# First FFN: the two SwiGLU multiplies of each pair move from GpSimd to VectorE

## The chip, the cores and the metric

The kernel runs on one Trainium2 chip, with the same program on all 8 cores. Each core computes the full output of the encoder for 64 of the 512 tokens, and it recomputes what it needs of its neighbours. No core waits for another one. The metric is the device time of the slowest core, in microseconds.

## The reference

Two layers with a norm in front of each part. The first layer has the combined mixer (latent attention and dilated attention), the second has neighbourhood attention on the token grid. Each layer ends with a SwiGLU FFN, and the trunk ends with a norm. What is changed here lies in the FFN of the first layer, and that is

```
h = h + (silu(n @ w_gate) * (n @ w_up)) @ w_down      # n = rmsnorm(h), 1024 -> 2816 -> 1024
```

The kernel multiplies the sums with the inverse norm after the matmul. For one block of hidden columns, with g and u the raw gate and up sums and r the inverse norm per token, it computes silu(g * r) * r * u. So the silu is followed by two multiplies: by r, and by the up sum u. These two are the subject.

## The kernel before

**Slots.** One list of slots (line 64) orders all engines. A slot stands for one chunk of weights, here 1024 columns of 128 rows, 512 KB. Each engine has a loop over the slots and issues in slot s what belongs to it, so the order of the instructions on each engine is fixed by this list. The first FFN has 44 chunks u0 (gate and up) and then 22 chunks d0 (down). After that come 24 chunks c (the second layer's projections), 8 of oo, and the second FFN with 44 u1 and 22 d1.

**Pairs.** Four u0 chunks make one pair q of hidden blocks: chunks 4q and 4q+1 give the two gate blocks, 4q+2 and 4q+3 the two up blocks. Each chunk takes 8 steps on TensorE (line 505, `pair_product`), and each step is a matmul with the high part of the weights on 368 columns (L508) and one with the low part on 184 columns (L509). A core has 184 tokens in this stage, so a pair's tiles (gated, hid, by_low) are 128 partitions by 2 x 184.

**Weights are split.** A landed chunk is split into a high part by ScalarE (`split`, line 868, a copy at L866) and a low part by VectorE (`split`, line 1141, a subtract at L1139, out w_lo or wf_lo). TensorE waits for the low part (line 671). There are four pairs of buffers for these parts: the chunks 0 and 1 of each four lie in w_hi/w_lo, the chunks 2 and 3 in wf_hi/wf_lo. The split of chunk c is issued in slot c-2, and it waits for chunk c-4 to be used.

**What follows a pair's matmuls**, in the order of the data:
1. ScalarE copies the low half of the gate sums (`gate_lows`, L866, by_low).
2. VectorE adds it (L1252) and multiplies by r (L1254): `gate`, in slot 4q+2.
3. ScalarE applies Silu in place (L937), in slot 4q+3.
4. GpSimd multiplies gated by r (L1554), in slot 4q+3.
5. ScalarE copies the low half of the up sums (`up_lows`), and VectorE adds it (`up`, L1261), in slot 4q+4.
6. GpSimd multiplies hid by gated (L1559), in slot 4q+4.
7. ScalarE makes the high part of h (`hidden_high`, L866, h), in slot 4q+5, ahead of the weight split and gate_lows of slot 4q+6.
8. VectorE makes the low part of h (`hidden_low`, L1139, h), in slot 4q+6. The down product then waits for h, two blocks at a time (line 753).

In every slot, ScalarE's and VectorE's weight split stands ahead of the FFN work of that slot. Beside the pair's two multiplies, GpSimd has in this stage four subtractions that prepare the bias table of the second layer (L1564, 128 x 368 each, at u0 chunks 22, 26, 30 and 34) and one memset. They wait for the tables bt and cm, which ScalarE's queue loads (L1091, L1092).

**Loads.** SyncE's queue issues the weight loads in chunk order. Each load waits until its place in the raw buffers is free (line 450); for most chunks this is when VectorE has made the low part of the place's former chunk.

Of the kernel before, what the change touches and what calls it, by code (L numbers as in the profile page):

```python
# [207 lines left out]
def build(nc, xT, gains, consts, tabK, tabA, tabB, tabBq, lnc, cmask, bias, fin_rows, streams, out):  # L208
    ctx = ExitStack()
    with ctx:  # L210
# [3 lines left out]
        def allocate(stack, name, shape, dt=F32):  # L214
            return stack.enter_context(nc.sbuf_tensor(name, shape, dt))

        def sb(name, shape, dt=F32):
            return allocate(ctx, name, shape, dt)
# [51 lines left out]
        rms_b = sb("rms_b", [P, W])  # L270
# [36 lines left out]
        with ffn0:  # L307
# [4 lines left out]
            gated = allocate(ffn0, "gated", [P, 2, W])  # L312
            hid = allocate(ffn0, "hid", [P, 2, W])
# [53 lines left out]
        def pair_at(s, lag):  # L367

            q, r = divmod(s - lag - C0, 3)
            return q if r == 0 and 0 <= q < 8 else None  # L370
# [5 lines left out]
        def past(s, lag=1):  # L376

            return (SLOTS[s - lag] if s >= lag else None) or ("", -1)

        def ffn_pair(s, lag, part):  # L380

            phase, i = past(s, lag)
            return i // 4 if phase == "u0" and i % 4 == part else None
# [11 lines left out]
        def twice(ap):  # L395
            return ap.unsqueeze(1).to_broadcast([ap.shape[0], 2, ap.shape[1]])
# [736 lines left out]
        def _(dve):  # L1133
            tt, sub, mul, add = nc.vector.tensor_tensor, ALU.subtract, ALU.mult, ALU.add
# [11 lines left out]
            def inverse(dst, name):  # L1146
                dve.wait_ge(root_done, ROOT_AT[name])
                nc.vector.reciprocal(dst, dst).then_inc(rms_done, 1)
# [97 lines left out]
            def gate(q):  # L1246

                dve.wait_ge(gate_low_done, q + 1)
                if q:
                    dve.wait_ge(hid_done, q)  # L1250
                b = 4 * (q % 2)
                tt(gated[:], ps[:, b:b + 2, 0:W], by_low[:], add).then_inc(gate_sum, 1)  # L1252
                dve.wait_ge(gate_sum, q + 1)
                tt(gated[:], gated[:], twice(rms_b[:]), mul).then_inc(gate_done, 1)  # L1254

            def up(q):
                dve.wait_ge(up_low_done, q + 1)
                if q:
                    dve.wait_ge(h_done, q)
                b = 4 * (q % 2) + 2  # L1260
                tt(hid[:], ps[:, b:b + 2, 0:W], by_low[:], add).then_inc(up_done, 1)  # L1261

            def hidden_low(q):
                dve.wait_ge(h_high, q + 1)
                low(h[:, 2 * q:2 * q + 2, 1, :], hid[:], h[:, 2 * q:2 * q + 2, 0, :]).then_inc(h_done, 1)
# [77 lines left out]
            for s in range(NS):  # L1343
                phase, i = past(s)
# [5 lines left out]
                q = pair_at(s, 10)  # L1350
# [8 lines left out]
                q = pair_at(s, 5)  # L1359
# [58 lines left out]
                if phase == "u0" and i % 4 == 1:  # L1418
                    if i == 1:
                        inverse(rms_b[:], "f0")  # L1420
                        dve.wait_ge(rms_done, ROOT_AT["f0"])
                    gate(i // 4)
                if phase == "u0" and i % 4 == 3:
                    up(i // 4)
                if ffn_pair(s, 3, 3) is not None:
# [5 lines left out]
                q = pair_at(s, 1)  # L1431
                if q:
                    keys_c(q)
                q = pair_at(s, 2)
                if q == 0:
                    keys_c(q)
                q = pair_at(s, 3)
# [3 lines left out]
                q = pair_at(s, 4)  # L1441
# [33 lines left out]
        @block.gpsimd  # L1475
        def _(pool):
            tt, sub, mul, add = nc.gpsimd.tensor_tensor, ALU.subtract, ALU.mult, ALU.add

            def low(out, full, high):
                return tt(out, full, high.bitcast(F32), sub)  # L1480

            def normalise(t, pu, n):
                pool.wait_ge(rden_done, t + 1)
                tt(pu, pu, rden[:, t:t + 1].to_broadcast([P, n]), mul).then_inc(norm_done, 1)  # L1484

            def residual(name, j):

                n = ("f0", "od").index(name)
                pool.wait_ge(sqb_done, 4 * n + j + 1)
                if j:  # L1490
                    if j > 1:
                        pool.wait_ge(acc_done, 3 * n + j - 1)
                    tt(sq_b[:, 0, :], sq_b[:, 0, :], sq_b[:, j, :], add).then_inc(acc_done, 1)

            def own_scaled(j):

                pool.wait_ge(res_done, 4 + j + 1)
                g = GAIN["od"] + 2 * j
                tt(xo[:, 2 * j:2 * j + 2, :], x[:, 2 * j:2 * j + 2, 0:NQ], gain[:, g:g + 2].unsqueeze(2).to_broadcast([P, 2, NQ]),
                   mul).then_inc(xo_done, 1)  # L1500

            nc.gpsimd.memset(qA[:], 0.0).then_inc(zero_done, 1)
            pool.wait_ge(gain_landed, 16)
            for j in range(4):
                g = GAIN["ev"] + 2 * j
                pool.wait_ge(x_landed[X_PART[2 * j]], 16)
                pool.wait_ge(x_landed[X_PART[2 * j + 1]], 16)
                tt(xq[:, 2 * j:2 * j + 2, :], x_all[:, 2 * j:2 * j + 2, 0:W],
                   gain[:, g:g + 2].unsqueeze(2).to_broadcast([P, 2, W]), mul).then_inc(xq_done, 1)
            for j in range(4):  # L1510
                pool.wait_ge(sq_act, j + 1)
                pool.wait_ge(sq_dve, j + 1)
                tt(sq[:, 2 * j, :], sq[:, 2 * j, :], sq[:, 2 * j + 1, :], add).then_inc(sq_added, 1)

            pool.wait_ge(tK_landed, 16)
            pool.wait_ge(rms_done, 1)
            tt(tK[0:2 * ROPE, :], tK[0:2 * ROPE, :], rms[0:2 * ROPE, :], mul).then_inc(tab_done, 1)
            pool.wait_ge(tB_landed, 16)
            tt(tBk[:], tBk[:], twice(rms[:]), mul).then_inc(tab_done, 1)
            pool.wait_ge(tBq_landed, 16)  # L1520
            tt(tBq[:], tBq[:], twice(rms[:, 0:W]), mul).then_inc(tab_done, 1)
            pool.wait_ge(tA_landed, 16)
            pool.wait_ge(tM_landed, 16)
            for s in range(NS):
                phase, i = past(s)
                t = tile_at(s, 1)
                if t is not None:
                    normalise(t, p[:, t % 4, :], S)
                q = pair_at(s, 5)
                if q is not None:  # L1530
                    normalise(NT + q, pC[:, q % 2, :], W)
                if past(s) == ("vB", 3):
                    pool.wait_ge(cn_hi_done, 1)
                    low(cn_kv_lo[:], c_kv[:], cn_kv_hi[:]).then_inc(cn_lo_done, 1)
                if past(s) == ("vB", 5):
                    pool.wait_ge(kpe_act, 1)
                    pool.wait_ge(cn_q_done, 2)
                    pool.wait_ge(cn_lo_done, 1)
                    nc.gpsimd.memset(qB[:], 0.0).then_inc(zero_done, 1)
                if phase == "B" and i % 4 == 1:  # L1540
                    n = 2 * (i // 4)
                    pool.wait_ge(swap_done, n + 1)
                    tt(sw[:], sw[:], tBk[:, 1, :], mul).then_inc(ropeB_mul, 1)
                if phase == "B" and i % 4 == 3:
                    pool.wait_ge(swap_done, 2 * (i // 4) + 2)
                    tt(sw[:, 0:W], sw[:, 0:W], tBq[:, 1, :], mul).then_inc(ropeB_mul, 1)
                for name, j, bank in residual_groups(s):
                    if name == "od":
                        own_scaled(j)
                    residual(name, j)  # L1550
                if ffn_pair(s, 2, 1) is not None:
                    q = ffn_pair(s, 2, 1)
                    pool.wait_ge(silu_done, q + 1)
                    tt(gated[:], gated[:], twice(rms_b[:]), mul).then_inc(srms_done, 1)  # L1554
                if phase == "u0" and i % 4 == 3:
                    q = i // 4
                    pool.wait_ge(up_done, q + 1)
                    pool.wait_ge(srms_done, q + 1)
                    tt(hid[:], hid[:], gated[:], mul).then_inc(hid_done, 1)  # L1559
                if phase == "u0" and i in (22, 26, 30, 34):  # L1560
                    pool.wait_ge(bias_landed, 16)
                    pool.wait_ge(cmask_landed, 16)
                    b = bt[:, (i - 22) // 2:(i - 22) // 2 + 2, :]
                    tt(b, twice(cm[:]), b, sub).then_inc(bt_done, 1)  # L1564
                if past(s) == ("u0", 38):
                    nc.gpsimd.memset(qC[:], 0.0).then_inc(zero_done, 1)
# [144 lines left out]
```

## Time and profile before

| what | value |
|---|---|
| median of 3 runs | 488.08 us (488.04 to 489.86) |
| profiled execution, its own time | 488.55 us |
| its span (core 0, the slowest) | 486.8 us |
| spans of the cores | 482.8 to 486.8 us |
| PE busy | 447.7 us (92%) |
| DVE busy | 266.7 us (55%) |
| ACT busy | 222.3 us (46%) |
| POOL busy | 112.0 us (23%) |

Engines are PE (TensorE matmuls), PEld (its weight loads), DVE (VectorE), ACT (ScalarE), POOL (GpSimd) and SP (SyncE). A busy share is a mean over stages with different limits, so it does not say what bounds a stage. The rows further down are of the first FFN. In a row of the timeline the bracket at the end holds the idle time ahead of the instruction and what ended it. A time is in us from the start of the span.

### The profile page before, as it was taken

The numbers are of one execution on the slowest core, as the hardware profiler recorded it, in microseconds if no ns is written. First come the engines' busy times: TensorE is split into PE (matmuls) and PEld (weight loads), VectorE is DVE, ScalarE is ACT, GpSimd is POOL, SyncE is SP. The second block draws the span as 40 slices with busy tenths as digits, with TensorE's granted clock in tenths as the row PEclk, the third lists the DMA queues.
The fourth block names the chain that finished last, engine by engine and source line by source line (L and its number), as shares of the span: only waits on it lengthen the run. The fifth ranks groups of instructions, "written<-read, shape, count | busy, mean of one in ns | idle before, by whom it ended". The sixth has DMA issues, their size and how long they took to land.

```text
span 486.8 us, 7339 instructions; the slowest of 8 cores (482.8 to 486.8 us)
## 1 busy us (share of the span) xinstructions
PE 447.7 (92%) x2750; PEld 354.5 (73%) x2750; DVE 266.7 (55%) x424; ACT 222.3 (46%) x401; POOL 112.0 (23%) x95
## 2 busy tenths in 40 slices
PE   2897999899989969999999996999989999899994
PEld 1685877667668959999999896999888895333431
DVE  1778446565553185667886776465666762311100
ACT  3623456556564266455644654454465553311201
POOL 1642103333443021333465432011100000000000
PEclk9997999999999988999999998999999999999998
DMA  8974213120153779999877667877579997999991
GB/s 214 328 211 111 70 45 114 44 65 2 44 158 103 244 237 326 322 348 313 249 220 208 218 205 207 283 217 261 172 234 330 344 356 240 315 344 349 316 343 50
DMA packets 33602, 106.61 MB, mean 219 GB/s; under 512 B 3936, under 2 KB 5728, under 8 KB 33568
## 3 DMA queue, kind: packets, MB, share of 16 engines
q1 hardware_dynamic: 32832, 104.85, 67.6%
q10 hardware_dynamic: 736, 1.31, 1.0%
q8 instruction: 22, 0.36, 0.3%
q14 instruction: 12, 0.10, 0.1%
HBM read 105.88 MB, written 0.26 MB: 218 GB/s over the span
## 4 chain that ended last, share of the span: by engine, by line
PE 63%; DVE 12%; issue 10%; ACT 6%; POOL 5%; DMA 2%; ACTq 0%; SPq 0%; DVEq 0%; POOLq 0%
PE ps L508 13%; PE ps L664 12%; PE ps L509 6%; DVE w_lo L1139 5%; PE ps L501 4%; PE ps L502 4%; PE ps L503 4%; PE ps L733 3%; POOL hid L1559 3%; ACT w_hi L866 2%; PE ps L570 2%; PE ps L562 2%; DMA x_all<-in_xT 2%; PE ps L589 2%; PE ps L770 2%
## 5 line engine op out<-in xcount | busy, mean ns | idle before, releaser
L508 PE MATMUL ps<-xb,w_hi 128*128 128x368 f32 x240 | 74.5, 376 | 6.7 <-DVE xb L1243 3.1
L508 PE MATMUL ps<-xb,wf_hi 128*128 128x368 f32 x240 | 69.5, 361 | 0.5 <-DVE xb L1243 0.5
L509 PE MATMUL ps<-xb,w_lo 128*128 128x184 f32 x240 | 60.4, 252 | 0.0
L509 PE MATMUL ps<-xb,wf_lo 128*128 128x184 f32 x240 | 59.2, 247 | 0.0
L508 PEld LDWEIGHTS ps<-xb,w_hi 128*128 128x128 f32 x240 | 46.6, 194 | 11.8 <-DVE w_lo L1139 7.4
L1139 DVE TENSOR_TENSOR w_lo<-w_raw,w_hi 128x512 fp32r<-128x512 f32 (+2 forms) x37 | 37.1, 1009 | 23.4 <-ACT w_hi L866 23.3
L509 PEld LDWEIGHTS ps<-xb,w_lo 128*128 128x128 f32 x240 | 47.4, 198 | 0.0
L509 PEld LDWEIGHTS ps<-xb,wf_lo 128*128 128x128 f32 x240 | 45.9, 191 | 0.0
L508 PEld LDWEIGHTS ps<-xb,wf_hi 128*128 128x128 f32 x240 | 45.1, 188 | 0.7 <-DVE xb L1243 0.7
L1139 DVE TENSOR_TENSOR w_lo<-w_early,w_hi 128x1024 fp32r<-128x1024 f32 x21 | 25.6, 1223 | 20.2 <-ACT w_hi L866 20.2
L1139 DVE TENSOR_TENSOR wf_lo<-w_early,wf_hi 128x1024 fp32r<-128x1024 f32 x22 | 32.2, 1471 | 8.0 <-ACT wf_hi L866 8.0
L1484 POOL TENSOR_TENSOR p<-p,small 128x512 f32<-128x512 f32 x24 | 25.7, 1079 | 44.0 <-DVE small L1164 44.0
L866 ACT ACTIVATE w_hi<-w_raw 128x512 fp32r<-128x512 f32 (+2 forms) x37 | 27.0, 739 | 16.4 <-PE ps L503 7.5
L501 PE MATMUL ps<-xn_hi,w_hi 128*128 128x512 f32 (+1 forms) x48 | 23.0, 479 | 10.1 <-DVE xn_lo L1331 10.1
L1554 POOL TENSOR_TENSOR gated<-gated,rms_b 128x368 f32<-128x368 f32 x11 | 19.3, 1750 | 55.8 <-ACT gated L937 55.8
L508 PE MATMUL ps<-h,wf_hi 128*128 128x368 f32 x80 | 26.0, 391 | 4.1 <-DVE h L1139 3.9
L508 PE MATMUL ps<-h,w_hi 128*128 128x368 f32 x96 | 27.9, 361 | 0.6 <-DVE w_lo L1139 0.3
L866 ACT ACTIVATE wf_hi<-w_early 128x1024 fp32r<-128x1024 f32 x22 | 22.9, 1048 | 6.4 <-PE ps L509 6.4
L509 PE MATMUL ps<-h,w_lo 128*128 128x184 f32 x96 | 23.8, 248 | 0.0
L1559 POOL TENSOR_TENSOR hid<-hid,gated 128x368 f32<-128x368 f32 x11 | 21.0, 1913 | 11.3 <-DVE hid L1261 11.3
L733 PEld LDWEIGHTS ps<-o,w_raw 128*128 128x128 f32 x128 | 20.1, 190 | 3.9 <-issue 3.9
L733 PE MATMUL ps<-o,w_raw 128*128 128x184 f32 x128 | 21.4, 320 | 1.3 <-issue 0.7
(267 smaller groups left out, 1028.4 us busy)
## 6 DMA issues: line engine op xcount, KB each, us to landing
w_early<-in_w_u SPq DMA_DIRECT2D x36, 512.0 KB, 13.3
w_early<-in_w_d SPq DMA_DIRECT2D x24, 512.0 KB, 11.5
w_raw<-in_w_u SPq DMA_DIRECT2D x19, 512.0 KB, 6.3
w_early<-in_w_c SPq DMA_DIRECT2D x12, 512.0 KB, 6.4
w_raw<-in_w_d SPq DMA_DIRECT2D x11, 512.0 KB, 5.3
w_late<-in_w_u SPq DMA_DIRECT2D x10, 512.0 KB, 16.9
w_raw<-in_w_B SPq DMA_DIRECT2D x16, 256.0 KB, 2.7
w_raw<-in_w_eo SPq DMA_DIRECT2D x8, 512.0 KB, 4.7
```

The costliest lines, as they stand in the source:

```text
L501: mm(dst, lhs[0], rhs[0], start=first, stop=False, **kw)
L502: mm(dst, lhs[0], rhs[1], start=False, stop=False, **kw)
L503: return mm(dst, lhs[1], rhs[0], start=False, stop=final, **kw)
L508: mm(halves(dst[:, 0:2 * n], n), lhs[0], pair, start=first, stop=False, skip_group_check=True)
L509: return mm(dst[:, 0:n], lhs[1], pair[:, 0, :], start=False, stop=final, skip_group_check=True)
L664: mm(ps[0:NQ, bank, 0:n], lhs, w[:, 0:n], start=first, stop=final)
L733: last = mm(ps[:, m // 2, (m % 2) * W:(m % 2 + 1) * W], raw_tile(c, j), o[:, k, :], start=(k == 0 and m % 2 == 0), stop=(k == 7), skip_gro ...
L866: return nc.scalar.activation(out, in_, ACT.Copy, scale=scale)
L1139: return tt(out, full, high.bitcast(F32), sub)
L1484: tt(pu, pu, rden[:, t:t + 1].to_broadcast([P, n]), mul).then_inc(norm_done, 1)
L1554: tt(gated[:], gated[:], twice(rms_b[:]), mul).then_inc(srms_done, 1)
L1559: tt(hid[:], hid[:], gated[:], mul).then_inc(hid_done, 1)
```

## The change

The two multiplies leave GpSimd's program and enter VectorE's. The multiply by r becomes `gate_scaled`, in the same slot as before (4q+3), behind VectorE's weight split of that slot. The multiply by the up sum stands inside `up`, right behind VectorE's add, in slot 4q+4. Both wait for the same semaphores as before, and raise the same ones. Tiles, shapes and types stay. GpSimd's other work in the stage stays too, in its order.

```diff
+            def gate_scaled(q):
+                dve.wait_ge(silu_done, q + 1)
+                tt(gated[:], gated[:], twice(rms_b[:]), mul).then_inc(srms_done, 1)
+
             def up(q):
                 dve.wait_ge(up_low_done, q + 1)
                 if q:
                     dve.wait_ge(h_done, q)
                 b = 4 * (q % 2) + 2
                 tt(hid[:], ps[:, b:b + 2, 0:W], by_low[:], add).then_inc(up_done, 1)
+                dve.wait_ge(up_done, q + 1)
+                dve.wait_ge(srms_done, q + 1)
+                tt(hid[:], hid[:], gated[:], mul).then_inc(hid_done, 1)
...
                     gate(i // 4)
+                if ffn_pair(s, 2, 1) is not None:
+                    gate_scaled(ffn_pair(s, 2, 1))
                 if phase == "u0" and i % 4 == 3:
                     up(i // 4)
...
-                if ffn_pair(s, 2, 1) is not None:
-                    q = ffn_pair(s, 2, 1)
-                    pool.wait_ge(silu_done, q + 1)
-                    tt(gated[:], gated[:], twice(rms_b[:]), mul).then_inc(srms_done, 1)
-                if phase == "u0" and i % 4 == 3:
-                    q = i // 4
-                    pool.wait_ge(up_done, q + 1)
-                    pool.wait_ge(srms_done, q + 1)
-                    tt(hid[:], hid[:], gated[:], mul).then_inc(hid_done, 1)
```

## Rows read from the trace of the kernel before

**Rows 1.** Waits, longest first: who waited for whom, us, times, longest.
```profile
ACT h L866 <- POOL hid L1559: 35.2, 11, 3.5
```

**Rows 2.** Timeline of TensorE's weight loads: start, us, instruction, idle before.
```profile
239.84 0.19 PEld L508 LDWEIGHTS ps<-xb,w_hi 128*128 128x128 f32 x1 [0.36 <-DVE w_lo L1139]
242.45 0.19 PEld L508 LDWEIGHTS ps<-xb,w_hi 128*128 128x128 f32 x1 [0.35 <-DVE w_lo L1139]
...
289.68 0.19 PEld L508 LDWEIGHTS ps<-h,w_hi 128*128 128x128 f32 x1 [0.35 <-DVE w_lo L1139]
292.30 0.19 PEld L508 LDWEIGHTS ps<-h,w_hi 128*128 128x128 f32 x1 [0.35 <-DVE w_lo L1139]
```

**Rows 3.** Timeline of TensorE's matmuls: the first step of four chunks or stretches.
```profile
192.04 0.35 PE L508 MATMUL ps<-xb,w_hi 128*128 128x368 f32 x1
...
196.51 0.36 PE L508 MATMUL ps<-xb,wf_hi 128*128 128x368 f32 x1
...
299.81 0.67 PE L508 MATMUL ps<-h,wf_hi 128*128 128x368 f32 x1 [3.92 <-DVE h L1139]
...
306.16 0.43 PE L508 MATMUL ps<-h,w_hi 128*128 128x368 f32 x1
```

**Rows 4.** Timeline of VectorE over one pair of the first FFN.
```profile
229.99 0.53 DVE L1252 TENSOR_TENSOR gated<-ps,by_low 128x368 f32<-128x368 f32 x1
230.56 0.54 DVE L1254 TENSOR_TENSOR gated<-gated,rms_b 128x368 f32<-128x368 f32 x1
...
231.48 1.22 DVE L1139 TENSOR_TENSOR w_lo<-w_early,w_hi 128x1024 fp32r<-128x1024 f32 x1
232.63 1.98 DVE L1139 TENSOR_TENSOR wf_lo<-w_raw,wf_hi 128x1024 fp32r<-128x1024 f32 x1
234.53 0.53 DVE L1261 TENSOR_TENSOR hid<-ps,by_low 128x368 f32<-128x368 f32 x1
...
238.56 1.23 DVE L1139 TENSOR_TENSOR w_lo<-w_raw,w_hi 128x1024 fp32r<-128x1024 f32 x1 [2.36 <-ACT w_hi L866]
239.70 0.53 DVE L1252 TENSOR_TENSOR gated<-ps,by_low 128x368 f32<-128x368 f32 x1
```

**Rows 5.** Timeline of ScalarE over the same pair.
```profile
231.14 0.51 ACT L937 ACTIVATE gated<-gated 128x368 f32<-128x368 f32 x1 [1.01 <-DVE gated L1254]
...
232.50 0.46 ACT L866 ACTIVATE by_low<-ps 128x368 f32<-128x368 f32 x1
...
237.06 0.51 ACT L866 ACTIVATE h<-hid 128x368 fp32r<-128x368 f32 x1 [3.15 <-POOL hid L1559]
237.48 1.04 ACT L866 ACTIVATE w_hi<-w_raw 128x1024 fp32r<-128x1024 f32 x1
```

**Rows 6.** Timeline of GpSimd: this pair's two multiplies, and a table subtraction.
```profile
231.73 1.80 POOL L1554 TENSOR_TENSOR gated<-gated,rms_b 128x368 f32<-128x368 f32 x1 [4.40 <-ACT gated L937]
235.14 1.89 POOL L1559 TENSOR_TENSOR hid<-hid,gated 128x368 f32<-128x368 f32 x1 [1.61 <-DVE hid L1261]
...
243.20 1.96 POOL L1564 TENSOR_TENSOR bt<-cm,bt 128x368 f32<-128x368 f32 x1
```

**Rows 7.** Stretch: length, busy (count) PE PEld DVE ACT POOL, PEclk, DMA share, GB/s.
```profile
299.80:306.30 6.50, 6.49 (x25) 6.49 (x26) 2.32 (x2) 1.06 (x1) 0.00 (x0) 0.50 0.77 187
```

**Rows 8.** Load of the mask table: its issue, and KB and median us to landing.
```profile
191.09 0.46 ACTq L1092 DMA_DIRECT2D cm<-in_cmask  x1
...
cm<-in_cmask ACTq DMA_DIRECT2D x1, 92.0 KB, 11.0
```

**Rows 9.** Two later stretches, columns as in rows 7.
```profile
298.10:350.00 51.90, 49.28 (x324) 48.39 (x324) 31.04 (x37) 23.10 (x31) 3.56 (x6) 0.93 0.76 242
...
376.00:384.00 8.00, 8.00 (x71) 7.38 (x71) 5.03 (x13) 4.83 (x12) 0.99 (x2) 1.00 1.00 340
```

**Rows 10.** Core 1: its span and clock, and its stop in front of the down product.
```profile
core 1: 484.0 us, clock 0.981
...
298.64 0.28 PEld L508 LDWEIGHTS ps<-h,wf_hi 128*128 128x128 f32 x1 [4.14 <-DVE h L1139]
```

## The prediction

> **What bounds the kernel now.** I read the page's busy shares first. TensorE is busy 92% of the span, so only stretches in which it stands still, or runs at a lower clock, can be gained. The list of waits comes next: ScalarE's copy that makes the high part of h waited 35.2 us for GpSimd's multiply, 11 times [rows 1]. By itself this costs nothing, since ScalarE is not the bound. The timeline of the weight loads shows where it reaches TensorE. From chunk 9 of the first FFN to the second chunk of the down product, TensorE stands still ahead of the first two chunks of each four, for 0.35 us each time (0.68 us ahead of one of them in four pairs), always for w_lo [rows 2]. Then it stands 3.92 us inside the third down chunk, for the last pair's h [rows 3], and after this stop it runs at a granted clock of 0.50, its lower level of 1.2 GHz, for 6.35 us [rows 7].
>
> The length of a pair tells who sets the pace. Two chunks without a stall take 196.51 - 192.04 = 4.47 us [rows 3], so four take 8.94, a chunk 2.24 and a step 0.28. But VectorE's gate add comes every 239.70 - 229.99 = 9.71 us [rows 4]. The pace is set by a ring that does not contain TensorE at all. From the gate add (time 0) it goes over VectorE's queue to the up add at 4.54, to GpSimd's multiply from 5.15 to 7.04 [rows 6], to ScalarE's h at 7.07 and the weight split behind it at 7.49 [rows 5], to w_lo at 8.57 and back to the gate add at 9.71 [rows 4]. TensorE follows and waits for each first w_lo.
>
> **The change part by part.**
>
> *The multiply by the up sum.* It leaves the ring as 1.96 us (end of the up add at 235.07, end of GpSimd's at 237.03; 235.14 + 1.89) and enters it as one VectorE multiply. The same operation on the same tiles is L1254, 0.54 us [rows 4]. From below, nothing can be less than zero; from above, GpSimd's own 1.89. I take 0.54, as it is the same engine, shape and type.
>
> *The multiply by r.* It was beside the ring, but not free. The wf_lo split that ran against it took 1.98 us, and the next instruction started 1.90 behind it, where the w_lo split just before it has 1.15 [rows 4]. It ended 1.08 us after GpSimd's multiply did (231.73 + 1.80 = 233.53) [rows 6], so it stood still until then. So 0.75 goes, and 0.54 comes, since VectorE now makes this multiply itself. Its new wait, for silu, stands ahead of the wf_lo splits and the up add. It costs nothing as long as silu ends (231.14 + 0.51 = 231.65) [rows 5] before the w_lo split ahead of the multiply does (232.63) [rows 4]: cover of 0.98 us.
>
> *The new ring.* Gate add 0; gate multiply 0.57; w_lo split 1.49 to 2.64; multiply by r to 3.18; wf_lo split 1.15, to 4.33; up add 0.57 (the distance from an add to the multiply that waits for it), to 4.90; multiply to 5.44; ScalarE's h and split, 238.56 - 237.06 = 1.50 with 0.03 of hand-over, to 6.97; w_lo 1.14, to 8.11. VectorE's other wf_lo split ends at 5.44 + 1.15 = 6.59, in time. So the ring takes 8.11 us instead of 9.71, and TensorE needs 8.94. The bound changes: TensorE sets the pace, with 0.83 us of slack per pair, and the stalls for w_lo vanish. Once it does, ScalarE and VectorE work closer behind TensorE and the splits are some microseconds ahead.
>
> *Gain in the up part.* 40 chunks from chunk 4 (192.04) to the first down chunk (289.68) take 97.64 us; 40 x 2.24 = 89.60. Gain 8.04. The next down chunk comes 292.30 - 289.68 = 2.62 later [rows 2] instead of 2.24: gain 0.38.
>
> *The stop for the last pair.* Let T be the start of the first down chunk. Low up sums T+0.5; add T+1.1; multiply T+1.64; h T+2.1. ScalarE's split of the down chunk that follows waits for TensorE at T+2.24, takes 1.08 (237.48 to 238.56), and w_lo 1.14, to T+4.46; the low part of h, a multiply's length, T+5.0. TensorE needs it four steps into the third chunk, T + 2 x 2.24 + 4 x 0.28 = T+5.6. The stop is gone, by 0.6 us. Gain 3.92.
>
> *The clock.* Without a stop there is nothing in front of which the clock falls: in the first FFN before it the granted clock is full, with stalls of 0.35 to 0.68. From 299.81 to 306.16 there are 12 steps, 6.35 us, and at 0.28 they take 3.36. Gain 2.99. If some short stop remains and the clock still falls, this and part of the 3.92 is lost.
>
> *The table subtractions.* GpSimd's queue holds little but these now, so all four move forward to when the mask has landed, about 191.09 + 11.0 = 202 [rows 8], instead of one per pair behind a multiply. There they run back to back for some 8 us at 1.96 each [rows 6], against VectorE's splits. The wf_lo row gives 0.75 us of standing still for one of them, 3.0 us for the four, spread over nearly two pairs; the most is their whole length, 7.8 us. Against this stand two slacks of 0.83 and the 1.35 us by which the first pair's last multiply is shorter, 3.0 us together. Cost between 0 and 4.8 us; I take 0, by the wf_lo row, which is the only one with such a meeting in full.
> The Trainium skill, page "SBUF — State Buffer", section "SBUF: two separate sides", has a rule on this that speaks against the change in this one place: a VectorE instruction with two SBUF inputs and a GpSimd instruction take a shared port as an exclusive lock, and the later one stands until the other has ended. The wf_lo row agrees. How it would go here to the letter is the second rival below; by it the sum is up to 4.8 us smaller, by the row it is not.
>
> *Sum.* 8.04 + 0.38 + 3.92 + 2.99 = 15.3 us. All later stages start from TensorE's progress, so they move forward as a whole. Against the profiled execution's own time: 488.55 - 15.3 = 473.2 us; its time was 0.5 above the median of the runs, so 473.0 is the forecast. The slowest core need not stay the same: core 1 has the same stalls and a stop of 4.14 [rows 10], and without any gain of clock it ends at 484.0 - 12.3 = 471.7 of span, against core 0's 486.8 - 15.3 = 471.5. This agrees.
>
> **The rivals.**
>
> *The last pair's stop stays in part.* Its slack is only 0.6 us. If it is late by 1 us and the clock falls all the same, 8.04 + 0.38 + 2.9 = 11.3 is gained: 477 us. For it: the clock costs more than the stop. Against it: stalls of 0.68 did not lower the clock.
>
> *The four subtractions hold the splits for their whole length.* They meet VectorE's queue one after the other between 202 and 210, and each holds one split for 1.96 us: 7.8 less the 3.0 of slack, 4.8 us of stalls, 478 us. For it: now nothing separates them on GpSimd's queue. Against it: 1.96 is their length with splits beside them, and only 0.75 of the 1.80 of such an instruction stood against the split [rows 4, 6].
>
> *The gain is given back to the DMAs.* The later stages run at a DMA share of 1.00 and 340 GB/s [rows 9]. If the weights of the down product or the projections came too late, the gain would end there. In the down stage 242 x 51.9 = 12.6 MB move [rows 9]; with 1.7 us of stop and 2.99 of clock less it is 47.2 us, 266 GB/s, below the 340. The saturated stretch begins only when the down product has ended, so it moves along. If half of the gain were lost: 481 us.
>
> *VectorE's multiplies cost as much as GpSimd's, and VectorE becomes the bound (slower).* The place is VectorE's queue in a pair. With 1.80 and 1.89 instead of 0.54 each, the ring is 8.11 + 1.26 + 1.35 = 10.72 us, 1.0 above now, over nine pairs 9 us: 497 us, the stop unchanged. It decides from 1.34 us per multiply, where the ring passes 9.71. For it: all splits and now the whole FFN work are on one engine. Against it: L1254's 0.54 stands 11 times.
>
> *It does not do what it says:* another wait keeps the pair at 9.7 us, and only the last stop is shortened. Then 2 to 7 us are gained, some 484 us. Against it: the ring has no other member that is longer.
>
> **How the numbers follow.** The forecast 0.66; last stop stays 0.12; subtractions 0.06; DMAs 0.05; another wait 0.06; VectorE slower 0.03; 0.02 for no difference from something unforeseen. The range holds the forecast with its unknowns (0.5 below for the multiplies' hand-overs and 1.5 for clock luck at other places, and above the rivals of the last stop and of the subtractions): 470.5 to 479. A measurement of this kernel tells about 0.5% (2.4 us) from no change: faster 0.94, same 0.03, slower 0.03.
>
> **What would show it.** Right: gate adds every 8.94 us; no idle time on the weight loads for w_lo in the up part; the wf_lo split near 1.22 us in late pairs, longer only near 202 to 212; no stop in the third down chunk and full clock over 290 to 340; the subtractions in one block near 202. Wrong: a pair longer than 9 us, a multiply of over 1 us on VectorE, a granted clock of 0.50 in the down part, or waits of TensorE or ScalarE for a landing in the down part or the projections.

## The result

The changed kernel takes 474.03 us (median of 8 runs, 473.23 to 474.92) against 488.86 us of the kernel before in 8 runs beside it. The ratio is 0.9702, with a 95% interval of 0.9686 to 0.9717. The profiled execution took 473.19 us, and its slowest core is core 5 with a span of 471.4 us. The forecast was 473.0 in a range of 470.5 to 479.0.

The page of the changed kernel, its line of busy time and the chain by engine:

```profile
span 471.4 us, 7339 instructions; the slowest of 8 cores (469.8 to 471.4 us)
...
PE 438.5 (93%) x2750; PEld 349.7 (74%) x2750; DVE 274.4 (58%) x446; ACT 225.7 (48%) x401; POOL 69.3 (15%) x73
...
PE 74%; DVE 10%; ACT 6%; issue 4%; DMA 2%; POOL 1%; SPq 1%; ACTq 1%; DVEq 0%
```

VectorE has 22 instructions more and only 7.7 us more of busy time (266.7 before). GpSimd has lost 42.7 us of busy time (112.0 before), about half of which was waiting: its 22 multiplies had 40.3 us, and at the 0.99 us that one of them takes when it meets nothing (last_pool, below) they would have 21.8, an estimate.

VectorE over one late pair of the changed kernel, core 5 (start, us, instruction, idle before), the counterpart of [rows 4]:

```profile
269.18 0.54 DVE L1252 TENSOR_TENSOR gated<-ps,by_low 128x368 f32<-128x368 f32 x1 [0.37 <-ACT by_low L866]
...
271.80 0.54 DVE L1258 TENSOR_TENSOR gated<-gated,rms_b 128x368 f32<-128x368 f32 x1
272.25 1.22 DVE L1139 TENSOR_TENSOR wf_lo<-w_raw,wf_hi 128x1024 fp32r<-128x1024 f32 x1
273.66 0.54 DVE L1265 TENSOR_TENSOR hid<-ps,by_low 128x368 f32<-128x368 f32 x1 [0.19 <-ACT by_low L866]
274.23 0.54 DVE L1268 TENSOR_TENSOR hid<-hid,gated 128x368 f32<-128x368 f32 x1
274.69 1.22 DVE L1139 TENSOR_TENSOR wf_lo<-w_raw,wf_hi 128x1024 fp32r<-128x1024 f32 x1
...
278.14 0.54 DVE L1252 TENSOR_TENSOR gated<-ps,by_low 128x368 f32<-128x368 f32 x1 [0.37 <-ACT by_low L866]
```

The gate adds are 8.96 us apart. The wf_lo split is back at 1.22 us. What VectorE waits for now is `by_low`, and ScalarE in its turn made that copy only when TensorE (`PE ps L509`) had finished the chunk:

```profile
268.67 0.48 ACT L866 ACTIVATE by_low<-ps 128x368 f32<-128x368 f32 x1 [1.11 <-PE ps L509]
```

TensorE sets the pace.

TensorE's weight loads on the same core, all rows with idle time between 190 and 305 us, the counterpart of [rows 2]:

```profile
204.76 0.19 PEld L508 LDWEIGHTS ps<-xb,wf_hi 128*128 128x128 f32 x1 [0.80 <-DVE wf_lo L1139]
207.91 0.19 PEld L508 LDWEIGHTS ps<-xb,wf_hi 128*128 128x128 f32 x1 [0.90 <-DVE wf_lo L1139]
300.14 0.19 PEld L508 LDWEIGHTS ps<-h,w_hi 128*128 128x128 f32 x1 [0.40 <-DVE w_lo L1139]
```

GpSimd in that stretch (x4: the four subtractions in one row, back to back):

```profile
201.19 5.59 POOL L1564 TENSOR_TENSOR bt<-cm,bt 128x368 f32<-128x368 f32 x4 [20.95 <-DMA cm<-in_cmask]
```

The nineteen stalls for w_lo are gone, and so is the stop in the third down chunk. Two new stalls of together 1.7 us stand beside the four table subtractions. The third row belongs to the down product, where the kernel before has the same one.

In the comparisons below, one die or both ran at a lower clock in most executions of every kernel, so there I compare the spans of the four cores of an undisturbed die (cores 0 to 3 or 4 to 7, median granted clock above 0.975): their median, averaged over the runs in which that die was undisturbed.

### The profile page after: what moved, and what is told of

Its sections match the earlier page's. It is cut to its first block, busy times and chain, and to the rows that moved or that the text cites. A ratio compares the mean times of both kernels' runs of the same rounds, so it can differ in the third digit from the quotient of the medians.

```text
span 471.4 us, 7339 instructions; the slowest of 8 cores (469.8 to 471.4 us)
## 1 busy us (share of the span) xinstructions
PE 438.5 (93%) x2750; PEld 349.7 (74%) x2750; DVE 274.4 (58%) x446; ACT 225.7 (48%) x401; POOL 69.3 (15%) x73
## 4 chain that ended last, share of the span: by engine, by line
PE 74%; DVE 10%; ACT 6%; issue 4%; DMA 2%; POOL 1%; SPq 1%; ACTq 1%; DVEq 0%
PE ps L508 22%; PE ps L664 13%; PE ps L509 10%; PE ps L733 3%; DVE w_lo L1139 3%; PE ps L501 3%; PE ps L502 3%; PE ps L503 3%; PE ps L570 2%; DMA x_all<-in_xT 2%; PE ps L562 2%; PE ps L589 2%; PE ps L770 2%; PE ps L723 2%; ACT w_hi L866 1%
## 5 line engine op out<-in xcount | busy, mean ns | idle before, releaser
L508 PE MATMUL ps<-xb,w_hi 128*128 128x368 f32 x240 | 72.5, 370 | 2.8 <-DVE xb L1243 2.8
L509 PE MATMUL ps<-xb,w_lo 128*128 128x184 f32 x240 | 60.6, 253 | 0.0
L509 PE MATMUL ps<-xb,wf_lo 128*128 128x184 f32 x240 | 59.2, 247 | 0.0
L509 PEld LDWEIGHTS ps<-xb,w_lo 128*128 128x128 f32 x240 | 47.5, 198 | 0.0
L509 PEld LDWEIGHTS ps<-xb,wf_lo 128*128 128x128 f32 x240 | 45.9, 191 | 0.0
L1139 DVE TENSOR_TENSOR wf_lo<-w_early,wf_hi 128x1024 fp32r<-128x1024 f32 x22 | 28.2, 1292 | 4.5 <-ACT wf_hi L866 4.5
L509 PE MATMUL ps<-h,w_lo 128*128 128x184 f32 x96 | 23.8, 248 | 0.0
L866 ACT ACTIVATE w_hi<-w_early 128x1024 fp32r<-128x1024 f32 x21 | 22.0, 1053 | 2.7 <-PE ps L509 2.2
L508 PE MATMUL ps<-h,wf_hi 128*128 128x368 f32 x80 | 22.9, 358 | 0.2 <-DVE wf_lo L1139 0.2
L501 PEld LDWEIGHTS ps<-xn_hi,w_hi 128*128 128x128 f32 (+1 forms) x48 | 9.3, 193 | 17.6 <-issue 12.9
```

Source lines behind the costliest of these rows:

```text
L501: mm(dst, lhs[0], rhs[0], start=first, stop=False, **kw)
L508: mm(halves(dst[:, 0:2 * n], n), lhs[0], pair, start=first, stop=False, skip_group_check=True)
L509: return mm(dst[:, 0:n], lhs[1], pair[:, 0, :], start=False, stop=final, skip_group_check=True)
L866: return nc.scalar.activation(out, in_, ACT.Copy, scale=scale)
```

## The experiments

The theory is the ring of the prediction: the multiply by the up sum is in it, GpSimd's length for it was the price, and without it TensorE sets the pace. The main rival is contention: what counts is that GpSimd's instructions hold up VectorE's splits, and the gain comes from the other multiply. The expectations are in times; the time of the changed kernel lies 3 to 4 us above such a span (474.0 against 470.3 and 470.9 on its two dies). The spans, with the die, the number of runs and their standard deviation:

| kernel | span, us (die, runs) | deviation, us |
|---|---|---|
| before | 485.1 (die 1, 9) | 0.8 |
| changed | 470.8 (die 1, 7) | 0.4 |
| spread | 470.1 (die 1, 10) | 0.7 |
| up_only | 470.3 (die 1, 5) | 0.7 |
| r_only | 479.7 (die 1, 5) | 1.1 |
| last_only | 481.6 (die 0, 2), 482.6 (die 1, 2) | |
| last_pool | 470.9 (die 0, 5) | 0.5 |
| extra1 | 472.2 (die 0, 4) | 0.7 |

The last three ran on another chip, where the kernel before had 485.0 (die 0, 2 runs) and 485.3 (die 1, 4 runs). In its first timing the changed kernel had 470.3 on die 0 and 470.9 on die 1 (9 runs). Extra3 and the last two runs had no such die and are told below.

### after_again: the changed kernel beside the others

No edit against the changed kernel.

> The changed kernel itself, to stand beside the others on one chip. Expected 474 us, a ratio of 0.970 to the kernel before, a pair of the first FFN every 8.96 us, and two short stalls of TensorE (together 1.7 us on the weight loads) at 204 to 208 us.

It has 470.8 against 485.1 us, 14.3 less, on the undisturbed die. That is the gain of the result again (a ratio of 0.970 of the spans). The times go by the other die here, and they miss the expectation: 481.97 against 492.68 us, a ratio of 0.978. The late pairs take 8.96 us on all eight cores. The stalls at 204 to 208 us are smaller than expected: 0.79, 0.31 and 0.22 us on three cores and none on five.

### up_only: only the multiply by the up sum moves

Against the changed kernel:

```diff
-                if ffn_pair(s, 2, 1) is not None:
-                    gate_scaled(ffn_pair(s, 2, 1))
...
+                if ffn_pair(s, 2, 1) is not None:
+                    q = ffn_pair(s, 2, 1)
+                    pool.wait_ge(silu_done, q + 1)
+                    tt(gated[:], gated[:], twice(rms_b[:]), mul).then_inc(srms_done, 1)
```

> Only the multiply by the up sum is on VectorE; GpSimd keeps the multiply by the inverse norm. Theory (a ring through VectorE, GpSimd and ScalarE set the pace, and this multiply stood in it with 1.96 us): the ring is 8.11 - 0.54 + 0.75 = 8.3 us, below TensorE's 8.96, so all of the gain is there: 474 us, or 472.8 since the table subtractions stay one per pair behind GpSimd's multiply. The wf_lo split beside GpSimd's multiply still takes 1.98 us. Rival (what counted was GpSimd holding up VectorE's splits, 0.75 us per pair): most of the stalls stay, over 480 us.

All of the gain is there: 470.3 us. GpSimd in the catching-up pairs and in one with a table subtraction, core 5:

```profile
208.43 1.81 POOL L1561 TENSOR_TENSOR gated<-gated,rms_b 128x368 f32<-128x368 f32 x1 [6.51 <-ACT gated L937]
216.76 1.80 POOL L1561 TENSOR_TENSOR gated<-gated,rms_b 128x368 f32<-128x368 f32 x1 [6.51 <-ACT gated L937]
...
235.27 1.96 POOL L1566 TENSOR_TENSOR bt<-cm,bt 128x368 f32<-128x368 f32 x1
```

The ring takes 216.76 - 208.43 = 8.33 us, where 8.3 was worked out, and TensorE needs 8.96. GpSimd's multiply by r still holds up a VectorE split in each pair, and it costs nothing. So it was not this hold on VectorE that cost the gain in the kernel before. It was the second multiply, in its place in the ring. How much of that multiply's own 1.89 us was a wait for VectorE is seen in last_pool below.

### r_only: only the multiply by the inverse norm moves

Against the changed kernel:

```diff
-                dve.wait_ge(up_done, q + 1)
-                dve.wait_ge(srms_done, q + 1)
-                tt(hid[:], hid[:], gated[:], mul).then_inc(hid_done, 1)
...
+                if phase == "u0" and i % 4 == 3:
+                    q = i // 4
+                    pool.wait_ge(up_done, q + 1)
+                    pool.wait_ge(srms_done, q + 1)
+                    tt(hid[:], hid[:], gated[:], mul).then_inc(hid_done, 1)
```

> Only the multiply by the inverse norm is on VectorE; GpSimd keeps the multiply by the up sum. Theory (ring): 9.71 - 0.75 + 0.46 = 9.4 us, TensorE still waits each pair, the last pair's stop is 3.3 to 3.9 us and the clock still falls behind it: 3 to 4 us gained, 485 us. Rival (contention on the splits is what counted): most of the gain is here, 476 us or less.

The kernel has 479.7 us, 5.4 less than before; the ratio of its times to those of the kernel before is 0.9883 (0.9862 to 0.9905). VectorE on core 5:

```profile
264.14 1.23 DVE L1139 TENSOR_TENSOR w_lo<-w_early,w_hi 128x1024 fp32r<-128x1024 f32 x1 [2.36 <-ACT w_hi L866]
265.28 0.53 DVE L1252 TENSOR_TENSOR gated<-ps,by_low 128x368 f32<-128x368 f32 x1
...
273.51 1.23 DVE L1139 TENSOR_TENSOR w_lo<-w_early,w_hi 128x1024 fp32r<-128x1024 f32 x1 [2.37 <-ACT w_hi L866]
274.65 0.53 DVE L1252 TENSOR_TENSOR gated<-ps,by_low 128x368 f32<-128x368 f32 x1
```

GpSimd, then ScalarE, in the second of these pairs:

```profile
270.09 1.89 POOL L1561 TENSOR_TENSOR hid<-hid,gated 128x368 f32<-128x368 f32 x1 [6.54 <-DVE hid L1265]
```

```profile
272.02 0.51 ACT L866 ACTIVATE h<-hid 128x368 fp32r<-128x368 f32 x1 [2.83 <-POOL hid L1561]
```

The pair takes 9.37 us (265.28 to 274.65), as the ring says (9.4). VectorE idles 2.36 us for ScalarE, which waits for GpSimd. TensorE waits once per pair, and the stop in the third down chunk is still 3.82 us. I had summed the gain too low (3 to 4 us), because I left out that the pairs with a table subtraction also come down from 10.03 to 9.37: there the subtraction stood between GpSimd's two multiplies (the one at 243.20 in [rows 6] has the next multiply by the up sum behind it, at 245.11), and now it comes behind the second one. The rival, most of the gain here, falls.

### extra1 and extra3: more multiplies in the ring

Against the changed kernel:

```diff
+                dve.wait_ge(acc_done, 3)
+                for e in range(3, 3 - 3, -1):
+                    tt(sq_b[:, e, :].rearrange("p (a w) -> p a w", w=W), hid[:], gated[:], mul)
                 tt(hid[:], hid[:], gated[:], mul).then_inc(hid_done, 1)
```

This is extra3; in extra1 the loop runs once. The added wait is for GpSimd's last use of `sq_b`, which lies before this stage. The result of these multiplies is not used.

> The changed kernel, and in each pair one more multiply of hid by gated on VectorE between the up add and the multiply, into a tile that nobody reads. Ring theory: 0.83 us of slack, one more costs 0.46 to 0.54, so pairs stay at 8.96 us and the time is within 0.8 us of the changed kernel's. Rival (VectorE had no slack left): a pair is 0.5 longer, 4 to 5 us more.

> The changed kernel with three such extra multiplies per pair. Ring theory: 7.98 (the ring as now measured) + 3 x 0.46 to 0.54 = 9.4 to 9.6 us per pair, 0.5 above TensorE's 8.96, stalls for w_lo are back, 4 to 5 us over the up part, plus a stop of about 1 us and perhaps the clock (3) in the third down chunk: 479 to 482. Rival (only VectorE's busy time counts): its work is 7.5 us per pair, with 1.4 to 1.6 more 8.9 to 9.1: 474 to 475.

With one more, no late pair has a stall, and a pair stays at TensorE's length; while VectorE catches up, the gate adds come every 8.44 us, which is 7.98 and one multiply of 0.46. The kernel has 472.2 us, against 470.3 to 470.9 for the changed one: 1.3 to 1.9 us more, which I had put at under 0.8. The stalls beside the table subtractions have grown, to 0.7 to 2.5 us by core, 1.8 as a mean, where the changed kernel's profile has 0.4. With three more, VectorE on core 5 in two late pairs:

```profile
269.31 0.53 DVE L1252 TENSOR_TENSOR gated<-ps,by_low 128x368 f32<-128x368 f32 x1
...
274.08 1.45 DVE L1270 TENSOR_TENSOR sq_b<-hid,gated 128x368 f32<-128x368 f32 x3
...
277.51 1.23 DVE L1139 TENSOR_TENSOR w_lo<-w_early,w_hi 128x1024 fp32r<-128x1024 f32 x1 [0.39 <-ACT w_hi L866]
278.65 0.53 DVE L1252 TENSOR_TENSOR gated<-ps,by_low 128x368 f32<-128x368 f32 x1
```

The pair is 9.34 us (269.31 to 278.65). The changed kernel's ring was 7.98 us while it caught up (gate adds at 208.92 and 216.90), and 7.98 + 3 x 0.45 = 9.33. On core 5 TensorE has two stalls of together 3.1 us beside the table subtractions, and from 258 us on one per pair; on core 7 they come in every pair from 218 us on. The stop is back with 3.5 us on all cores. The cores with the highest clocks (0.979 and 0.978) have spans of 481.7 and 481.0 us, which fits the ring (479 to 482) and not the rival that only busy time counts (474 to 475). By these lengths the changed kernel has room for two such multiplies per pair, (8.96 - 7.98) / 0.45 = 2.2, and a third is paid; two were not run.

### last_only and last_pool: the last pair by itself

Last_only makes both multiplies on VectorE for the last pair alone and leaves the other ten on GpSimd; last_pool is the reverse, with `==` and `!=` exchanged. Last_only against the kernel before:

```diff
...
+                if q == FP - 1:
+                    dve.wait_ge(up_done, q + 1)
+                    dve.wait_ge(srms_done, q + 1)
+                    tt(hid[:], hid[:], gated[:], mul).then_inc(hid_done, 1)
...
+                if ffn_pair(s, 2, 1) is not None and ffn_pair(s, 2, 1) == FP - 1:
+                    gate_scaled(ffn_pair(s, 2, 1))
...
-                if ffn_pair(s, 2, 1) is not None:
+                if ffn_pair(s, 2, 1) is not None and ffn_pair(s, 2, 1) != FP - 1:
...
-                if phase == "u0" and i % 4 == 3:
+                if phase == "u0" and i % 4 == 3 and i // 4 != FP - 1:
```

> The kernel before, with both multiplies on VectorE for the last pair alone. The stalls of the up part stay (pair 9.7 to 10.0 us). The stop in the third down chunk was 3.92 us. Theory (sum of the prediction): the chain of the last pair is shorter by 1.96 - 0.54 = 1.4 us and by 0.75 - 0.46 = 0.3, so a stop of 2.2 us stays, and the clock still falls behind it: 1.7 us gained, 486.5. Rival (such a short stop leaves the clock alone): 3 more, 483.5.

> The changed kernel, with both multiplies back on GpSimd for the last pair alone. The last pair's chain is T+0.5, add T+1.1, GpSimd 1.9 to T+3.1 or, if it waits for a split of VectorE, to T+3.6, h T+4.0, split T+5.1, w_lo T+6.3, low part T+6.8, against the T+5.6 at which TensorE needs it: a stop of 0.7 to 1.3 us. Theory A: the clock falls to 0.5 behind it as it did behind the stop of 3.92, and the time is 3 to 4.5 us above the changed kernel's (477.5). Theory B: a stop of about 1 us does not lower the clock: 1 us above (475).

In last_only the stop is 2.46 us on TensorE's weight loads, where 2.2 was worked out and 4.15 stood before. The kernel has 481.6 and 482.6 us by the two dies, 2.7 to 3.4 less than before, and not 1.7. Most of the rest comes from the clock. The stretch from 296 to 310 us of the kernel before on cores 0 and 1, and under it that of last_only on cores 0 and 1 (columns as in [rows 7]; PEclk is the third last number):

```profile
296.00:310.00 14.00, 10.19 (x51) 10.19 (x52) 5.26 (x5) 4.52 (x5) 0.56 (x1) 0.76 0.84 243
296.00:310.00 14.00, 11.36 (x71) 11.36 (x71) 6.48 (x8) 4.56 (x6) 0.40 (x1) 0.88 0.91 298
```

```profile
296.00:310.00 14.00, 11.76 (x84) 11.54 (x84) 8.64 (x11) 4.81 (x6) 0.24 (x1) 1.00 0.83 254
296.00:310.00 14.00, 13.87 (x88) 13.65 (x87) 6.34 (x9) 5.55 (x8) 0.40 (x1) 0.88 0.90 321
```

Behind the stop of the kernel before, cores 0 and 6 have 0.76 in this stretch and the other six 0.88. Behind the shorter stop, cores 0 and 3 have 1.00 and the other six 0.88. Neither of my two theories is right for all cores.

In last_pool no core has a stop, and the kernel has 470.9 us. I had worked out a stop of 0.7 to 1.3. Its two shortest executions took 474.7 and 474.8 us, near the 475 of theory B, but that is luck: theory B had a stop in it. VectorE around that pair, core 0, and under it all that GpSimd does there:

```profile
277.37 1.75 DVE L1139 TENSOR_TENSOR wf_lo<-w_top,wf_hi 128x1024 fp32r<-128x1024 f32 x1 [0.17 <-ACT wf_hi L866]
279.04 0.53 DVE L1265 TENSOR_TENSOR hid<-ps,by_low 128x368 f32<-128x368 f32 x1
279.91 1.80 DVE L1139 TENSOR_TENSOR wf_lo<-w_raw,wf_hi 128x1024 fp32r<-128x1024 f32 x1 [0.35 <-ACT wf_hi L866]
```

```profile
276.23 1.79 POOL L1564 TENSOR_TENSOR gated<-gated,rms_b 128x368 f32<-128x368 f32 x1 [69.30 <-ACT gated L937]
279.64 0.99 POOL L1569 TENSOR_TENSOR hid<-hid,gated 128x368 f32<-128x368 f32 x1 [1.62 <-DVE hid L1265]
```

Here GpSimd's multiply takes 0.99 us and not 1.89. It starts at 279.64, when VectorE is idle, and now VectorE's split stands: 1.80 us instead of 1.22. In the kernel before, the split came first (234.98 against 235.14 of [rows 6]), since ScalarE had its part ready long before, and GpSimd stood:

```profile
234.98 1.21 DVE L1139 TENSOR_TENSOR wf_lo<-w_raw,wf_hi 128x1024 fp32r<-128x1024 f32 x1
```

So of the 1.96 us that GpSimd's multiply had in the ring, about 0.9 were waiting for VectorE's split. Without them the ring would be 9.71 - 0.90 = 8.8 us, already under TensorE's 8.96. That is an estimate: in no run does GpSimd's multiply start first in every pair, so whether a changed order alone would have given the gain is open. The Trainium skill, page "SBUF — State Buffer", section "SBUF: two separate sides", says that whichever of the two starts first keeps the shared port for its whole instruction. The trace agrees, with 0.99 and 1.80 in one order and 1.89 and 1.21 in the other.

### spread and spread_2: the table subtractions one per pair

Against the changed kernel; the added wait lets each subtraction start only behind the up sum of its pair:

```diff
                 if phase == "u0" and i in (22, 26, 30, 34):
+                    pool.wait_ge(up_done, i // 4 + 1)
                     pool.wait_ge(bias_landed, 16)
```

> The changed kernel, but each of GpSimd's four table subtractions also waits until VectorE has made the up sum of its pair (pairs 5 to 8), so they are spread over four pairs as in the kernel before. Theory: in the changed kernel the four run back to back at 201 to 207 us, each takes 0.75 us or so of a VectorE instruction beside it, and this alone makes the two stalls in front of chunks 10 and 11. Then the stalls go, the late pairs keep 8.96 us (0.83 us of slack against 0.75 of standing still), and the time is 1.2 us less than the changed kernel's: 472.8. Rival: the stalls are the lag of the first pairs (ScalarE's queue issues DMAs for 2.2 us at 194 us). Then they stay, with less than half of the length gone, and the time is 474. Third: in late pairs the subtraction costs more than the slack, the pairs 5 to 8 take 9.1 us or more, and nothing is gained.

Core 5 of the run spread, GpSimd's first two subtractions, and under them VectorE in the first of these pairs:

```profile
234.91 1.33 POOL L1565 TENSOR_TENSOR bt<-cm,bt 128x368 f32<-128x368 f32 x1 [56.56 <-DVE hid L1265]
243.87 1.34 POOL L1565 TENSOR_TENSOR bt<-cm,bt 128x368 f32<-128x368 f32 x1 [7.63 <-DVE hid L1265]
```

```profile
235.32 2.00 DVE L1139 TENSOR_TENSOR wf_lo<-w_top,wf_hi 128x1024 fp32r<-128x1024 f32 x1
237.25 1.21 DVE L1139 TENSOR_TENSOR w_lo<-w_raw,w_hi 128x1024 fp32r<-128x1024 f32 x1
```

This core has no stall in the up part. Each subtraction still holds one split (2.00 us), and the pair is 8.96 us all the same (234.91 to 243.87). So late pairs have room for one. On the undisturbed die the kernel has 470.1 us against 470.8 of the changed one, 0.7 less where 1.2 was expected, with deviations of 0.7 and 0.4. The stalls differ from core to core and from one execution to the next. In the changed kernel's first profile only core 5 had the whole 1.7 us; cores 6 and 0 had 1.1 and 0.3, and five had none. Its profile in after_again has 0.8 at most, and that in after_3 none. In the profiles with one subtraction per pair (up_only, spread and spread_2, 24 cores) there is a single stall of 0.36 us, and it stands for w_lo at 201.8 us, beside no subtraction. So the block of subtractions makes the larger stalls, where the first pairs run late as well.

> The kernel of the run spread once more, since its time was 0.7 us below the changed kernel's by the undisturbed cores and the spread of either was as large. Theory: 0.7 to 1.2 us less than the changed kernel beside it (473.0 against 474.0), no stall at 200 to 210 us on most cores. Rival: the difference was chance, and the two medians lie within 0.3 us.

> The changed kernel itself, beside the run above on the same chip: 474 us, a ratio of 0.970 to the kernel before.

Spread_2 has 488.63 and after_3 489.53 us, medians of 8 runs each, with ranges that overlap (486.48 to 491.66; 487.44 to 515.93). Both sessions have the spread kernel ahead, by 0.7 and 0.9 us. That it is faster than both other kernels by half a microsecond to one is likely by the traces, but not shown by the times.

After_3 missed its expectation by far. Against 496.0 us of the kernel before in the same session the ratio is 0.9861 (0.9826 to 0.9896), not 0.970. The granted clock of most cores was 0.93 to 0.96 there, in both kernels; the spans fell by 11 us on die 0 and by 6 on die 1. So the 3% of the result is the gain at a mean granted clock of about 0.98, and at lower clocks these runs show less. Why is not worked out here.

## Why the prediction was right, and where it was not

**What set the pace.** Right, and borne out by five kernels: a ring through VectorE, GpSimd and ScalarE. Its lengths were worked out as 8.11, 8.3 and 9.4 us for the change and its two halves, and measured as 7.98, 8.33 and 9.37; with one and three more multiplies they are 8.44 and 9.34. The multiply by the up sum alone brings the ring under TensorE's 8.96. What the prediction did not see is that about half of that multiply's 1.89 us was itself a wait for VectorE (last_pool).

**The multiply's cost.** I took 0.54 from L1254. The instruction has 0.54 in the profile, but the next independent one starts 0.45 behind it (271.80 to 272.25), and this is what a place in the queue costs. It makes 0.09 of the 0.13 us by which the new ring is shorter than forecast.

**The up part.** The forecast was 40 x 2.24 = 89.6 us from chunk 4 to the first down chunk. Core 5 took from 190.58 to 281.90, 91.32 us: 89.6 and the 1.7 of new stalls. Each core against itself in the kernel before, the gain of this term was 6.1 us on core 5 and 7.6 to 8.0 on the five cores without new stalls, where 8.04 was forecast.

**The table subtractions.** This is the step that was mis-sized. I had bounded it by 0 and 4.8 us and taken 0; it measured 1.7 us on the slowest core and 0.4 as a mean of all eight. The four took 5.6 us together, not 8, and began at 201.19, near the 202 worked out. VectorE on core 5 beside them:

```profile
201.47 1.32 DVE L1258 TENSOR_TENSOR gated<-gated,rms_b 128x368 f32<-128x368 f32 x1
202.71 2.00 DVE L1139 TENSOR_TENSOR wf_lo<-w_early,wf_hi 128x1024 fp32r<-128x1024 f32 x1
...
205.19 0.74 DVE L1268 TENSOR_TENSOR hid<-hid,gated 128x368 f32<-128x368 f32 x1
205.86 2.00 DVE L1139 TENSOR_TENSOR wf_lo<-w_early,wf_hi 128x1024 fp32r<-128x1024 f32 x1
```

In late pairs these have 0.54, 1.22, 0.54 and 1.22 us, so VectorE was held for 2.5 us, less than the 3.0 of the prediction. Not this price was wrong, but the 3.0 us of slack set against it: 1.7 of the 2.5 reached TensorE. One per late pair the subtractions cost nothing (spread); back to back near 202 they cost up to 1.7. The same step made extra1 1.3 to 1.9 us slower where I had put 0.8 at most. My zero gave the first pairs credit for slack that they had not yet. Why they had so little is only argued: ScalarE's queue spends 2.2 us on two DMA issues at 194.28, so its splits, and VectorE's behind them, had little lead when the subtractions came. The rival by which each holds a split for its whole length (4.8) was too high.

**The last stop.** Right: gone on all eight cores. The low part of h ended at 286.64 + 0.53 = 287.17 on core 5, 5.3 us behind T (281.90), where 5.0 was forecast and 5.6 was the limit. The rival of a stop that stays in part did not come true, and last_pool shows that even GpSimd's multiplies would have made it here.

**The clock.** The direction was right: no core has less than 1.00 between 296 and 310 us. The size was right for the core from which I took it and too large for most others. On core 0 the slow stretch had cost 2.99 us; six of eight cores had half of it, 0.88 against 0.76 over the same 14 us. The forecast was for the slowest core, which was one of the two. For core 1 the prediction reckoned with no gain of clock and a longer stop. Its slow stretch had half the length of core 0's, and its stop was the same: the 4.14 of [rows 10] is a row of the weight loads, where core 0 has 4.15, and the 3.92 is a row of the matmuls. Its span fell by 13.1 us, not 12.3. Added up for the mean of the cores, 8.04 - 0.4 + 0.38 + 3.92 + 1.9 (the mean of two times 2.99 and six times 1.5, an estimate from the clocks) = 13.8 us; the mean of the eight spans fell by 13.7 (484.35 to 470.66). The slowest span fell by 15.4, because the two cores with the longest slow stretch had been the slowest, and now nothing sets them apart.

**How close the number came** is in part luck. The spans of the single cores fell by 12.0 (core 4) to 16.0 us (core 0), and the 15.3 of the sum was worked out for core 0. Core 5, which is now the slowest, fell by 12.8, with 1.7 us of stalls that the sum did not have. The miss in the stalls and the shorter slow stretches of most cores do not show in the time, since the time goes by one core before and by another one after. (The sum itself gives 472.7 us for the median of the runs; the 473.0 of the forecast is that, rounded up.)

**The DMAs.** Right: on core 5 no wait for a landing appeared in the down part or the projections, and all later stages moved forward as a whole. Over 290 to 340 us of core 5 the DMAs moved 246 GB/s, against the 266 that I had worked out as needed and the 340 that they reach later.

**The slower rival**, VectorE as the bound, was decided at 1.34 us per multiply. They cost 0.45 in the queue. Extra3 shows that the limit is real: with 1.35 us more per pair the stalls, the stop and some 10 us are back.

## What to carry to other kernels

When several engines take turns on one item, look for the ring: follow one round over all queues until it comes back to its first instruction, and compare its length with what the bounding engine needs for the same work. An instruction counts for its place in the ring, not for its busy time. Here 1.4 us less in a ring of 9.7 (up_only) gave 3% of the kernel, though both engines of the trade were busy under 60%. The other multiply, of nearly the same length, took only 0.34 us off the ring when it moved alone and gave 5.4 us, a little more than a third. Part of an instruction's length in the ring can itself be a wait for another engine, so a change of order is worth a look before a change of engine.

When an instruction leaves a queue, ask what stood behind it: the waits it carried also kept its followers apart, and a follower that moves forward may collide with something new.

## What the runs showed that I had not expected

The length of a GpSimd multiply or subtraction of 128 x 368 depended on who had started first: 0.98 to 0.99 us with VectorE idle at its start, 1.33 when it came behind a short VectorE instruction of 0.54, 1.80 to 1.96 when it came behind a split. The recorded duration of such an instruction holds its wait.

TensorE's slow stretch behind a stop of the same length (4.14 to 4.16 us on the weight loads of all eight cores) differed from core to core by a factor of two. Behind 2.46 us (last_only) two of eight cores had none at all. Behind stalls of 2.1 to 2.3 us beside the table subtractions core 0 of extra1 had a slow stretch (a mean granted clock of 0.91 from 200 to 220 us), and five of eight cores of extra3 had one (0.92 from 208 to 230 us); the other three had 1.00, and so had the cores of extra1 whose longest stall was 0.7 to 1.7 us. So the price of a stop is known only as a range: its own length, and 0 to 3 us of lower clock.
